# Turning the gated GLA output by DMA in tiles 3 to 9, with the scaling placed later

**Profile.** How to read it: one execution, slowest core, us unless ns; L and a number is a source line. 1 busy time by engine, 2 the same in 40 slices (tenths; PEclk the granted TensorE clock), 3 DMA queues, 4 the chain that set the end, 5 groups by cost and what they waited for, 6 DMA issues and landing times.

```text
span 4543.3 us, 69130 instructions; the slowest of 8 cores (4516.2 to 4543.3 us)
## 1 busy us (share of the span) xinstructions
PE 4502.0 (99%) x21716; PEld 2048.9 (45%) x21716; DVE 2472.0 (54%) x4503; ACT 2043.3 (45%) x4040; POOL 100.3 (2%) x198
## 2 busy tenths in 40 slices
PE   8999999999999999999999999999999999999999
PEld 4444444444444444444444444444444444444444
DVE  6663564645646356463554646556465564645644
ACT  4444443544434444344443445445354453544433
POOL 0000000000000000000000000000000000000000
PEclk9999999999999999999999999999999999999999
DMA  9888988565568677786754445445454454454443
GB/s 193 173 165 180 219 207 224 167 189 181 170 185 208 183 201 205 200 207 195 205 177 170 158 153 178 155 170 171 153 170 159 162 173 159 169 152 166 153 153 135
DMA packets 142753, 805.65 MB, mean 177 GB/s; under 512 B 39648, under 2 KB 42080, under 8 KB 78560
## 3 DMA queue, kind: packets, MB, share of 16 engines
q1 hardware_dynamic: 90000, 610.84, 39.8%
q0 software_dynamic: 18304, 140.72, 18.8%
q10 hardware_dynamic: 34096, 49.68, 3.3%
HBM read 861.40 MB, written 114.29 MB: 215 GB/s over the span
## 4 chain that ended last, share of the span: by engine, by line
PE 91%; ACT 3%; DVE 2%; issue 2%; DMA 1%; ACTq 0%; DVEq 0%
PE pb L561 57%; PE pb L744 13%; PE pb L734 12%; PE pb L722 5%; ACT sb_sg L774 1%; ACT sb_sg L772 1%; PE pb L671 1%; PE pb L683 1%; PE pb L614 1%; ACT sb_sqj L863 1%; DMA sb_vog<-sb_ogtok 0%; ACT sb_sg L776 0%; DVE sb_S L1086 0%; PE pb L694 0%; PE pb L633 0%
## 5 line engine op out<-in xcount | busy, mean ns | idle before, releaser
L561 PE MATMUL pb<-sb_h,sb_wsl 128*128 128x512 bf16 x8320 | 1897.8, 380 | 3.7 <-DVE sb_sgc L542 0.9
L561 PEld LDWEIGHTS pb<-sb_h,sb_wsl 128*128 128x128 bf16 x8320 | 805.3, 98 | 983.2 <-issue 54.4
L772 ACT ACTIVATE sb_sg<-pb 128x512 f32<-128x512 f32 x736 | 434.9, 591 | 1077.1 <-PE pb L561 449.9
L542 DVE TENSOR_TENSOR sb_sg<-pb,sb_sg 128x512 f32<-128x512 f32 x608 | 417.4, 690 | 912.1 <-ACT sb_sg L776 706.6
L734 PE MATMUL pb<-sb_h,sb_wsl 128*128 128x512 bf16 x2816 | 670.3, 381 | 2.4 <-DVE sb_dgm L542 2.4
L744 PE MATMUL pb<-sb_hid,sb_wsl 128*128 128x512 bf16 (+1 forms) x2904 | 628.8, 373 | 0.0
L561 PE MATMUL pb<-sb_wsl,sb_h 128*128 128x512 bf16 x2528 | 592.2, 381 | 0.0
L774 ACT ACTIVATE sb_sg<-sb_sg 128x512 f32<-128x512 f32 x736 | 463.5, 630 | 69.1 <-ACT sb_sg L772 1.9
L776 ACT ACTIVATE sb_sg<-sb_sg 128x512 f32<-128x512 f32 x736 | 463.4, 630 | 69.2 <-ACT sb_sg L774 2.3
L744 PEld LDWEIGHTS pb<-sb_hid,sb_wsl 128*128 128x128 bf16 x2904 | 284.4, 98 | 324.9 <-issue 3.4
L734 PEld LDWEIGHTS pb<-sb_h,sb_wsl 128*128 128x128 bf16 x2816 | 275.8, 98 | 338.7 <-issue 21.1
(11 more groups left out here) (116 smaller groups left out, 2761.4 us busy)
## 6 DMA issues: line engine op xcount, KB each, us to landing
sb_wsl<-scr SPq DMA_DIRECT2D x365, 1024.0 KB, 5.8
sb_wsl<-scr SPq DMA_DIRECT2D x109, 768.0 KB, 5.7
sb_wsl<-scr SPq DMA_DIRECT2D x107, 704.0 KB, 4.5
sb_wsl<-w POOLq DMA_DIRECT2D x63, 1024.0 KB, 13.0
scr<-sb_wsl ACTq DMA_DIRECT2D x27, 1024.0 KB, 12.3
scr<-w POOLq DMA_DIRECT2D x54, 512.0 KB, 7.1
xs<-sb_xT SPq DMA_DIRECT2D x8, 2048.0 KB, 17.5
sb_xT<-xs SPq DMA_DIRECT2D x8, 2048.0 KB, 12.3
```

The source lines that it names most:

```text
L542: return nc.vector.tensor_tensor(out=out, in0=a, in1=b, op=ALU.mult)
L561: ins = P.matmul(out, a, b, start=(j == 0), stop=(j == n - 1))
L772: A.activation(out=buf[:], in_=pb[bank[step]][:, :], func=AF.Exp, scale=-1.0).then_inc(out_sem, 1)
```

**Timings so far.**

| what | before |
|---|---|
| device time, median of 2 runs | 4572.33 us (4549.61 to 4595.04) |
| the profiled execution | 4544.33 us |
| its span (slowest core; all cores 4516.2 to 4543.3) | 4543.3 us |
| PE busy | 4502.0 us, 99% |
| PEld busy | 2048.9 us, 45% |
| DVE busy | 2472.0 us, 54% |
| ACT busy | 2043.3 us, 45% |
| chain that ended last | PE 91%, ACT 3%, DVE 2%, issue 2%, DMA 1% |
| DMA | 805.65 MB, mean 177 GB/s |

**Task.**

```python
def reference(x, ...):
    for l in range(DEPTH):                       # DEPTH = 2
        h = rmsnorm(x, norm1_g[l])
        q, k, v, r, fz, gb_in, gc_in, cx, ga, gb = jnp.split(h @ w_in[l], split_pts, axis=-1)
        ...
        o = gla_chunk_causal(qh, kh, vh, ah)     # 4 heads x 256
        o = o * lax.rsqrt(jnp.mean(o * o, -1, keepdims=True) + NORM_EPS) * gla_norm_g[l]
        o = o.reshape(b_sz, s_len, VAL_WIDTH) * jax.nn.silu(r)
        y_a = o @ w_oa[l]
        ...
        mix = jax.nn.sigmoid(ga) * y_a + jax.nn.sigmoid(gb) * y_b
        x = x + mix @ w_o[l]
        ...                                      # SwiGLU, 2816 hidden
    return rmsnorm(x, final_g)
```

**Modification.** In tiles 3 to 8 slices 0, 1 and 2 are turned by the transposing DMA, slice 3 still by TensorE; in tile 9 all four are turned by DMA, as in tiles 10 to 15. Step G of slices 0 to 2 stands nine groups behind the issue, no longer three, in all tiles that have it; that of slice 3 stands behind the first gate group. A table `turned_by` gives each slice the semaphore and count that tell that it is turned.

```diff
-def by_dma(i, nl):
+def by_dma(i, ts, nl):
-    return i >= nl // DEPTH + 2
+    return i >= nl // DEPTH + 1 or (i >= 3 and ts < 3)
...
-        gla.setdefault(at[3], []).append((0 if by_dma(i, nl) else 3, ("T", i, ts)))
-        if by_dma(i, nl):
-            gla.setdefault(at[3] + 3, []).append((0, ("G", i, ts)))
+        gla.setdefault(at[3], []).append((0 if by_dma(i, ts, nl) else 3, ("T", i, ts)))
+        if by_dma(i, ts, nl) and ts < 3:
+            gla.setdefault(at[3] + 9, []).append((0, ("G", i, ts)))
...
             add(8, m, ("gate", i, dc, 0))
+        if dc == 0 and by_dma(i, 3, nl):
+            add(0, None, ("G", i, 3))
...
+        turned_by, n_pe, n_dma = {}, 0, [0] * 2
+        for i in range(NL):
+            for ts in range(NTS):
+                b = ts % 2
+                if by_dma(i, ts, NL):
+                    n_dma[b] += 16
+                    turned_by[4 * i + ts] = (turned[b], n_dma[b])
+                else:
+                    n_pe += 1
+                    turned_by[4 * i + ts] = (og_turned, n_pe)
...                                            # TensorE, step U
-                    pe.wait_ge(ogT_ready, 8 * min(i, NT + 2) + (0 if by_dma(i, NL) else 2 * ts))
+                    pe.wait_ge(ogT_ready, 8 * i + (0 if by_dma(i, 0, NL) else 2 * ts))
...                                            # ScalarE, step T
-                    A.dma_start_transpose(out=ogT_v[:, ts, :, :], in_=ogtok[ri][:, :]).then_inc(turned[ri], 16)
+                    A.dma_start_transpose(out=ogT_v[:, ts, :, :], in_=ogtok[ts % 2][:, :]).then_inc(turned_by[4 * i + ts][0], 16)
...                                            # VectorE, step O
-                    if n >= 4 * (NT + 2) + 2:
-                        dve.wait_ge(turned[ri], 16 * (n // 2 - 2 * NT - 4))
-                    else:
-                        dve.wait_ge(og_turned, n - 1)
+                    if n >= 2:
+                        dve.wait_ge(*turned_by[n - 2])
...                                            # VectorE, step G
-                    dve.wait_ge(turned[ts % 2], 16 * ((4 * i + ts) // 2 - 2 * NT - 3))
+                    dve.wait_ge(*turned_by[4 * i + ts])
```

More of the change, by code:

```diff
@@ L686, in tensor_program @@
                         ins.then_inc(o_sum, 1)
-                elif kind == "T" and not by_dma(i, NL):
+                elif kind == "T" and not by_dma(i, step[2], NL):
                     ts = step[2]
@@ L868, in scalar_program @@
                     A.activation(out=rs2[ri][:, :], in_=rs2[ri][:, :], func=AF.Exp, scale=-0.5).then_inc(head_rms, 1)
-                elif kind == "T" and by_dma(i, NL):
+                elif kind == "T" and by_dma(i, step[2], NL):
                     ts = step[2]
-                    ri = ts % 2
                     act.wait_ge(og_ready, 4 * (4 * i + ts + 1))
                     act.wait_ge(kv_sum, 4 * i + ts + 1)
-                    A.dma_start_transpose(out=ogT_v[:, ts, :, :], in_=ogtok[ri][:, :]).then_inc(turned[ri], 16)
+                    A.dma_start_transpose(out=ogT_v[:, ts, :, :], in_=ogtok[ts % 2][:, :]).then_inc(turned_by[4 * i + ts][0], 16)
                 elif kind == "C":
@@ L1098, in vector_program @@
                     dve.wait_ge(grs_ready, 8 * i + 4 + ts + 1)
-                    if n >= 4 * (NT + 2) + 2:
-                        dve.wait_ge(turned[ri], 16 * (n // 2 - 2 * NT - 4))
-                    else:
-                        dve.wait_ge(og_turned, n - 1)
+                    if n >= 2:
+                        dve.wait_ge(*turned_by[n - 2])
                     for hh in range(4):
                         hp = hh // 2
-                        V.scalar_tensor_tensor(out=ogtok[ri][:, hh * 256:(hh + 1) * 256],
+                        V.scalar_tensor_tensor(out=ogtok[n % 2][:, hh * 256:(hh + 1) * 256],
                                                in0=pb[BO[hp]][:, (hh % 2) * 256:(hh % 2 + 1) * 256],
@@ L1114, in vector_program @@
                         V.tensor_scalar_mul(out=half, in0=half, scalar1=pkc(96 + l * 2 + par)).then_inc(ogT_ready, 1)
-                elif kind == "T" and not by_dma(i, NL):
+                elif kind == "T" and not by_dma(i, step[2], NL):
                     ts = step[2]
                     src = pb[bank[step]][:, :].bitcast(BF16).rearrange("p (a b c) -> p a b c", b=2, c=128)
-                    dve.wait_ge(og_turned, 4 * i + ts + 1)
+                    dve.wait_ge(*turned_by[4 * i + ts])
                     dve.wait_ge(kv_sum, 4 * i + ts + 1)
```

**Outcome.** New time over old: 1.0124, so slower.

| | before | after |
|---|---|---|
| device time, median of all runs | 4556.55 us (17 runs) | 4670.43 us (19 runs) |
| ratio of undisturbed runs, 95% interval | | 1.0124 (1.0092 to 1.0157) |
| the profiled execution, its span | 4544.33, 4543.3 us | 4594.68, 4593.6 us |
| PE busy | 4502.0 us, 99% | 4498.3 us, 98% |
| chain: PE, DMA | 91%, 1% | 87%, 4% |

The ten runs after that it rests on took 4608.5 us in the median.

The account below looks back on a forecast made before the run. The prediction took TensorE to bound the kernel; 13.4 us of transposes, 4.9 of state-update waits and 1 to 2 from later scalings, about 20 us, led from 4544 and 4550 to 4527, put at 4530 us, range 4505 to 4572.

Parts of the forecast that it names:

- TensorE bounds the stretch, and 13.4 us of transposes leave it: Both layers: TensorE busy 299.05 and 299.51 of 300 us; 22 slices in tiles 3 to 9, 0.61 us each, give 13.4.
- what leaves TensorE shortens the span nearly one for one: Where the change acts: work taken off TensorE cuts time almost fully; moved work costs nothing while ScalarE's queue and VectorE keep up.
- 4.9 us of waits of the state update go: State update waited 7.0 us in ten tiles for VectorE's copy of the slice before; seven tiles lose it, 4.9 us.
- Later scalings save 1 to 2 us: First use of the turned tile: scalings six groups later save TensorE 1 to 2 us of its 2.8 us wait.
- will land later there, but VectorE's later scaling hides it: Layer one: added transposing DMAs land later than the second layer's 6.2 us median, 18.6 at most, at no cost.
- the DMA share of 0.76 against 0.50: Layer one's DMA share, 0.76, against 0.50 where transposing DMAs already ran; taken to mean later landings there.
- The strongest way to slower: Fuller first-layer stretch: transposing DMAs hold up weight loads, 6.2 us for each of 22 slices, 136 us, ending at 4666 us.

**Why the prediction was wrong.**

**Main cause of the outcome.** In tiles 5 to 8 the added transposing DMAs (12 a core) are in flight together with GpSimd's casting copies of the second layer's weights. There they need 3.3 to 60.0 us to land, 13.1 in the median of all cores, where in tiles 10 to 15 of the kernel before it was 3.0 to 20.6 us and 5.8. In tile 5 of the slowest core the rate of all DMA fell to 65 GB/s for ten microseconds. Weight loads come late (42.3 + 7.9 us of TensorE's waits on the slowest core), and a transpose's issue holds ScalarE for up to 23.8 us, which on another core stopped TensorE for 10.4 us by itself. After such waits the matmuls run for a while at a lower granted clock (0.54 in one stretch of ten microseconds). One transpose beside a casting weight load in tile 4 did the same on one core (41.8 us to landing, 14.1 us of wait). It costs 62.8 us in those four tiles on the slowest core, practically all of the growth of its span: 52.0 us of idle time, and 10.9 us more of matmul time at the lower clock.

With only those tiles' slices back on TensorE the ratio to before was 1.0015 in place of 1.0124; with the copies moved out of the transposes' stretches two runs took 4537 to 4538 us beside 4520 to 4526 before, about 1.003; with plain copies of the same bytes in the transposes' place it was 1.0016. The transposing form and the casting copies are both needed; moving the load of x away left about half of the loss (1.0061). Why the two hamper each other inside the DMA engines is open: cutting the copies' packets from 32 KB to 2 KB left 1.0090.

The Trainium skill, page "DMA: Bandwidth & Descriptors", section "Rules for kernel authors", says, of what has to be kept in order for right results, that a transpose next to ordinary DMAs needs nothing. In time it cost something here: beside casting copies the three transposes of tile 5 on one core took 40.0 us in the median to land, and plain copies in their place 4.9. The page "Advanced Engine Details and Errata" of the Trainium skill, section "X-Bar Transpose (TRN2)", calls transposing DMAs as fast as regular ones. In tiles 9 to 15, where no casting copy runs, the traces fit that (256 KB landed in 5.9 us in the median, against 6.4 us for the plain copies of the same bytes in tiles 5 to 8); beside casting copies they differ (13.1 us in the median, 60.0 at most).

Point by point:

- **TensorE bounds the stretch, and 13.4 us of transposes leave it.** Right as a count: 24.4 us fell to 11.0. Wrong as a price. The step that failed is "what leaves TensorE shortens the span nearly one for one": with plain copies in place of the transposes in tiles 5 to 8, 12 slices gave 3.2 us, where their transposes were counted at 7.3 and 3.7 us of waits went as well. TensorE's busy time fell by 4.5 us only, as a slice's transposes had held the next matmul back by 0.45 us and not by their 0.61. And TensorE waited 5.4 us for VectorE's hidden product and another of its products, where it had waited 0.2. An engine that is 99% busy can stand just ahead of another that has no slack at one place per tile.
- **4.9 us of waits of the state update go.** Right as a count: 7.0 us became 1.7 us on the slowest core, all of it in tiles 0 to 2, which the change leaves alone; in tiles 3 to 9 the wait is gone on every core, and it was 3.7 to 5.8 us before. As a price it fell with the step above, as other waits for VectorE took its place.
- **Later scalings save 1 to 2 us.** The sign was wrong. They lengthen tiles 10 to 13 from 278.1 to 279.3 us each. In tile 12 of one core the unusual gaps between starts of matmuls are the same before and after but for these (from the traces; 0.22 us is the usual gap, and from and to are what the matmuls read):

```text
us into the tile, gap, from -> to
before  111.4 gap 0.31  h,wsl -> S,qT      next update of the state at 124.2
after   111.4 gap 0.31  h,wsl -> S,qT
after   112.0 gap 0.37  S,qT  -> S,qT      next update of the state at 124.7
after   160.5 gap 0.89  h,wsl -> vog,wsl   (first use of the turned tile; none before)
```

  A scaling now stands between VectorE's state copies and the read that needs them, and that of slice 3 comes too late for the first use. With the scalings put back, tiles 10 to 13 took 1112.6 to 1113.1 us again, 4.8 us less. The waits that the term was taken from lay elsewhere: on the slowest core VectorE had waited 6.7 of its 11.0 us in tile 14, and TensorE its whole 2.8 us there. Late scalings do remove such a wait (tile 14 took up to 286.4 us before and 280.3 at most after), so over tiles 10 to 14 the core that took longest lost little, 1400.3 to 1400.8 us, and the quickest 5.8 us.
- **The added DMAs "will land later there, but VectorE's later scaling hides it".** This is the step that sent the time the wrong way. On the slowest core the scaling did hide the landing, and VectorE waited only 3.9 us; on another core it waited 8.5 us for one that took 54.5, and TensorE 7.3 behind it. What the transposes did to the other queues, and to ScalarE through their issue, was not hidden. The price was taken from a median of 6.2 us in the second layer, where GpSimd casts nothing, and the DMA share of 0.76 against 0.50 was read as a matter of degree. The difference was one of kind: in that stretch of the first layer GpSimd had issued 25 casting copies, and in that of the second none.
- **The strongest way to slower**, TensorE held up at weight loads, is what happened. It was priced at 136 us for 22 slices, 6.2 us each, and came to 63 us on the slowest core for the 12 slices of tiles 5 to 8, 5.2 us each. That the two prices lie close is luck: the 6.2 us were a landing time of the second layer, and the measured ones come from a few jams at the first two slices of a tile, of up to 12.1 us of wait, and from slower matmuls behind them.

Without the stalls the change would have gained nothing: tiles 5 to 8 gain 3.2 us on every core (with plain copies), tiles 3 and 4 together 0.8 and tile 9 0.9, and tiles 10 to 13 lose 5.0. With the slices of tiles 5 to 8 back on TensorE the kernel stayed slower by a little (1.0015, interval 1.0003 to 1.0027), and with plain copies there the ratio was 1.0016 (0.9999 to 1.0034).

**What to carry to other kernels.**

Before a DMA is moved into a fuller stretch, ask which kinds of transfer run there, not only what share is busy: here transposing DMAs held up weight loads and ScalarE beside casting copies, and held up no weight load in the second layer, beside plain ones. Watch the GB/s next to the DMA share: here a share over 1 at a quarter of the rate marked a jam. Take work off a 99% busy TensorE only after checking what it waits for next, and price a short group by when the next matmul starts, not by its busy time; place an in-place scaling where no one waits for the engine's next result, rather than as late as possible.

**What the runs showed of the hardware that was not expected.**

- Transposing DMAs of 256 KB beside casting copies from GpSimd's queue took 13.1 us in the median and up to 60.0 us from issue to landing, and held ScalarE's queue for up to 23.8 us at the issue; plain DMAs of the same bytes there landed in 3.9 to 17.7 us over all cores and took 0.5 us to issue.
- In the jam the DMA engines showed a share of 1.37 at 65 GB/s; 20 us before, 1.04 at 251 GB/s. Single 8 KB packets of weight loads, 0.31 us in the median, took up to 14.1 us on that core, and up to 7.0 us on the slowest core of the kernel before.
- Casting copies cut into 16 times as many packets, of 0.17 us each in the median, landed in 10.1 us instead of 7.5 in the median and lessened the jam only in part.
